# A macaron encoder block on eight cores: first weights in halves between the x tiles, squares on ScalarE, orders dealt anew up to the first Strassen pair

**Trace summary.** The page is one execution under the profiler, slowest core; times in us unless marked ns, Lnnn a source line. Parts: engine busy times, 40 slices in busy tenths (PEclk is TensorE's granted clock), DMA queues, the critical chain, the costliest instruction groups (busy, mean ns, idle before and its releaser), DMA issues.

```text
span 572.5 us, 9734 instructions; the slowest of 8 cores (567.0 to 572.5 us)
## 1 busy us (share of the span) xinstructions
PE 549.7 (96%) x4095; PEld 469.1 (82%) x4095; DVE 384.4 (67%) x486; ACT 209.9 (37%) x298; POOL 47.9 (8%) x31
## 2 busy tenths in 40 slices
PE   6899999799999999999999999999999999999976
PEld 6899999799999999999999999985887846533311
DVE  3988988798888979797988977562866473200000
ACT  5443804342444424242434423052833657120000
POOL 2311100000000000000000200050093200000000
PEclk8999999899999999999999999999999999999999
DMA  8942212821424241231424230399995979999995
GB/s 214 324 162 75 75 38 61 261 76 46 148 74 148 73 139 48 98 124 44 142 75 148 74 129 33 95 312 323 323 344 199 272 238 334 351 318 324 337 319 209
DMA packets 30923, 101.99 MB, mean 178 GB/s; under 512 B 3616, under 2 KB 5152, under 8 KB 30880
## 3 DMA queue, kind: packets, MB, share of 16 engines
q1 hardware_dynamic: 30336, 100.84, 53.6%
q10 hardware_dynamic: 544, 0.54, 0.3%
HBM read 100.56 MB, written 0.26 MB: 176 GB/s over the span
## 4 chain that ended last, share of the span: by engine, by line
PE 84%; DMA 8%; DVE 5%; issue 1%; ACT 1%; SPq 0%; DVEq 0%
PE ps L634 31%; PE ps L799 16%; PE ps L883 10%; PE ps L641 9%; DMA slot<-weights 8%; PE ps L763 3%; PE ps L648 3%; PE ps L941 2%; PE ps L1096 2%; PE ps L811 2%; DVE x_lo L1627 1%; PE ps L931 1%; PE ps L1067 1%; PE ps L1088 0%; DVE slot_lo L584 0%
## 5 line engine op out<-in xcount | busy, mean ns | idle before, releaser
L634 PE MATMUL ps<-xo_hi,slot_lo 128*128 128x264 f32 x288 | 82.0, 285 | 0.0
L634 PE MATMUL ps<-xo_hi,w_op_b 128*128 128x264 f32 x252 | 72.2, 287 | 3.4 <-DVE hid L1707 3.4
L634 PE MATMUL ps<-xo_lo,w_op_b 128*128 128x264 f32 x252 | 72.4, 287 | 0.0
L1674 DVE SCALAR_TENSOR_TENSOR h<-ps,h 128x528 f32<-128x528 f32 x80 | 56.0, 701 | 24.4 <-PE ps L799 17.4
L634 PE MATMUL ps<-xo_lo,w_op_a 128*128 128x264 f32 x252 | 71.6, 284 | 0.0
L634 PE MATMUL ps<-xo_hi,w_op_a 128*128 128x264 f32 x252 | 71.3, 283 | 0.0
L634 PEld LDWEIGHTS ps<-xo_hi,slot_lo 128*128 128x128 f32 x288 | 54.6, 190 | 0.0
L799 PE MATMUL ps<-hid_lo,down_hi 128*128 128x264 f32 x256 | 51.9, 284 | 0.0
L799 PE MATMUL ps<-hid_hi,slot_lo 128*128 128x264 f32 x256 | 51.9, 284 | 0.0
L799 PE MATMUL ps<-hid_hi,down_hi 128*128 128x264 f32 x256 | 51.6, 283 | 0.0
L634 PEld LDWEIGHTS ps<-xo_hi,w_op_b 128*128 128x128 f32 x252 | 48.2, 191 | 3.6 <-DVE hid L1707 3.6
(11 more groups left out here) (338 smaller groups left out, 1197.9 us busy)
## 6 DMA issues: line engine op xcount, KB each, us to landing
slot<-weights SPq DMA_DIRECT2D x164, 512.0 KB, 10.2
slot<-weights SPq DMA_DIRECT2D x19, 384.0 KB, 17.3
slot<-weights SPq DMA_DIRECT2D x8, 448.0 KB, 4.2
h<-xT SPq DMA_DIRECT2D x8, 264.0 KB, 9.1
m_k<-rot ACTq DMA_DIRECT2D x2, 264.0 KB, 10.3
na_bias<-bias SPq DMA_DIRECT2D x1, 416.0 KB, 10.5
slot<-weights SPq DMA_DIRECT2D x1, 256.0 KB, 15.3
out<-merged SPq DMA_DIRECT2D x1, 256.0 KB, 2.0
```

The costliest lines, as they stand in the source:

```text
L634: mm = nc.tensor.matmul(dst, x, y, start=first and n == 0, stop=last and n == 2)
L1674: stt(two(h[:, m, :]), banks(b), 0.5, two(h[:, m, :]), mul, add).then_inc(h_added, 1)
```

**Old kernel.**

| what | value |
|---|---|
| time, median of 2 | 574.05 us (573.36 to 574.73) |
| the profiled execution | 574.3 us, span 572.5 us (slowest core, core 6; cores 567.0 to 572.5) |
| TensorE busy | 549.7 us, 96% of the span |
| VectorE busy | 384.4 us, 67% |
| ScalarE busy | 209.9 us, 37% |
| GpSimd busy | 47.9 us, 8% |
| mean granted TensorE clock by core | 0.987 to 0.996 |
| chain that ended last | PE 84%, DMA 8%, DVE 5% |

**Computes.**

```
def rmsnorm(x, g):
    y = x * lax.rsqrt(jnp.mean(x * x, axis=-1, keepdims=True) + EPS)
    return y * g

def swiglu(x, w_gate, w_up, w_down):                 # 1024 -> 2816 -> 1024
    return (jax.nn.silu(x @ w_gate) * (x @ w_up)) @ w_down

h = concatenate([meta, x])                           # 16 + 512 tokens, 1024 wide, float32
h = h + 0.5 * swiglu(rmsnorm(h, ffn1_norm), ffn1_w_gate, ffn1_w_up, ffn1_w_down)
xn = rmsnorm(h, mix_norm); proj = xn @ w_in
...  # latent attention and 2-D neighbourhood attention, gated and merged, added to h
h = h + 0.5 * swiglu(rmsnorm(h, ffn2_norm), ffn2_w_gate, ffn2_w_up, ffn2_w_down)
return h[:, 16:]
```

**Patch.** The first two weight pieces are loaded in two halves each, placed between the x tiles, and their splits are made by halves as well; the gains are loaded through ScalarE's queue. The eight squares of x, of which GpSimd made four (and two sums), are all made by ScalarE and summed by VectorE. Their product n1 moves from before g1 to the middle of g1. The warm-up has 14 products for 12. The orders of ScalarE and VectorE are changed up to the first Strassen pair, and a2 goes ahead of d4.

```diff
-WARM_UP = 12
+WARM_UP = 14
+NORM_AT = 4
...
-FIRST_UNITS = ("d0 d1 d2 d3 a1 d4 a2 a6 a7 a5 d5 d6 d7 a4 a3 b1 b2 b6 b7 b5 b4 b3").split()
+FIRST_UNITS = ("d0 d1 d2 d3 a1 a2 d4 a6 a7 a5 d5 d6 d7 a4 a3 b1 b2 b6 b7 b5 b4 b3").split()
...
+        def split_parts(name, k):
+            c = SPLIT_NO[name]
+            return 2 * k + c + 1 if c < 2 else parts_until(c) + k + 1
...
-            sp.dma_start(gain[:], gains).then_inc(load_gain, 16)
-            for m in range(DK):
-                sp.dma_start(h[:, m, :], xT[m]).then_inc(load_x[m], 16)
-                if m < 2:
-                    load(m)
-            for c in (2, 3):
-                load(c)
+            load_tile(0)
+            first_half(0)
+            load_tile(1)
+            first_half(1)
+            load_tile(2)
+            load_tile(3)
+            second_half(0)
+            second_half(1)
+            load_tile(4)
+            load_tile(5)
+            load_tile(6)
+            load_tile(7)
+            load(2)
+            load(3)
...
+            def square_sums():
+                pe.wait_ge(ev("x_sq_summed"), 1)
+                for a in range(2):
+                    mm = nc.tensor.matmul(banks(PLAIN_BANKS["n1"])[:, a, :], ones[:], sq_sum[:, a * HALF:(a + 1) * HALF],
+                                          start=True, stop=True)
+                end(mm)
...
                 for k in range(DK):
+                    if name == "g1" and k == NORM_AT:
+                        square_sums()
                     mm = three_passes(banks(PLAIN_BANKS[name]), weight(name, k), x_tile(k), k == 0, k == DK - 1)
...
+            nc.scalar.dma_start(gain[:], gains).then_inc(load_gain, 16)
...
+            x_round(0)
+            split_hi("g0", 0)
+            x_round(1)
+            split_hi("u0", 0)
+            x_round(2)
+            x_round(3)
+            split_hi("g0", 1)
+            split_hi("u0", 1)
+            x_round(4)
+            x_square(0)
+            x_round(5)
+            x_square(1)
+            x_round(6)
+            x_round(7)
+            x_square(2)
+            x_square(3)
+            split_hi("g1")
+            x_square(4)
+            x_square(5)
+            x_square(6)
+            split_hi("u1")
+            x_square(7)
+            split_hi("g2")
+            root_of_squares()
             plain_silu(0)
             plain_silu(1)
...
+            split_lo("g0", 0)
+            x_rest(0)
+            x_rest(1)
+            split_lo("u0", 0)
+            x_rest(2)
+            x_rest(3)
+            split_lo("g0", 1)
+            split_lo("u0", 1)
+            x_rest(4)
+            x_rest(5)
+            add_square(1)
+            x_rest(6)
+            x_rest(7)
+            add_square(2)
+            add_square(3)
+            split_lo("g1")
+            add_square(4)
+            add_square(5)
+            add_square(6)
+            add_square(7)
+            split_lo("u1")
+            reciprocal_of_root()
             normed(0)
+            normed(1)
             scaled_gate(0)
-            normed(1)
-            scaled_gate(1)
-            plain_hid(0)
             normed(2)
             split_lo("g2")
+            scaled_gate(1)
+            normed(3)
+            plain_hid(0)
+            plain_hid(1)
             split_lo("u2")
-            plain_hid(1)
+            normed(4)
             hidden_lo(0, False)
             hidden_lo(0, True)
+            normed(5)
             split_lo("g3")
-            normed(3)
-            normed(4)
-            scaled_gate(2)
-            normed(5)
             normed(6)
             normed(7).then_inc(xo_normed, 1)
+            scaled_gate(2)
             split_lo("u3")
-            plain_hid(2)
...
         def _(gp):
 
-            for m in range(0, DK, 2):
-                gp.wait_ge(load_x[m], 16)
-                nc.gpsimd.tensor_tensor(x_sq[m][:], h[:, m, :], h[:, m, :], ALU.mult).then_inc(ev("x_sq_even"), 1)
-                if m % 4 == 2:
-                    gp.wait_ge(ev("x_sq_even"), m // 2 + 1)
-                    nc.gpsimd.tensor_tensor(x_sq[m][:], x_sq[m][:], x_sq[m - 2][:], ALU.add).then_inc(ev("x_sq_pair"), 1)
             gp.wait_ge(rstd_ready, 1)
```

More of the change, by code:

```diff
@@ L553, in piece_of, with split_hi @@
             return f"{'g' if x == 'a' else 'u'}{i}"
-        def split_hi(name):
+        def split_hi(name, only=None):
             raw, hi, _, before = split_place(name)
             c = SPLIT_NO[name]
-            if name[0] in "gud":
+            if only == 0:
+                nc.scalar.wait_ge(ev(f"half_loaded{c}"), 16)
+            elif name[0] in "gud":
                 arrived(nc.scalar, name)
@@ L569, in split_hi @@
                 job(nc.scalar, before)
-            for cols in parts(c):
+            for cols in parts(c)[0 if only is None else only:][:2 if only is None else 1]:
                 ins = nc.scalar.activation(hi[:, cols], raw[:, cols], ACT.Copy) if c < 2 else \
@@ L573, in split_hi, with split_lo @@
                 ins.then_inc(hi_done, 1)
-        def split_lo(name):
+        def split_lo(name, only=None):
             raw, hi, lo, _ = split_place(name)
@@ L581, in split_lo @@
             for k, cols in enumerate(parts(c)):
-                nc.vector.wait_ge(hi_done, parts_until(c) + k + 1)
+                if only is not None and k != only:
+                    continue
+                nc.vector.wait_ge(hi_done, split_parts(name, k))
                 ins = nc.vector.tensor_tensor(lo[:, cols], raw[:, cols], hi[:, cols], ALU.subtract) if c < 2 else \
@@ L589, in split_done @@
             c = SPLIT_NO[name]
-            eng.wait_ge(lo_done, parts_until(c + 1) if part is None else parts_until(c) + part + 1)
+            eng.wait_ge(lo_done, split_parts(name, part) if part is not None else parts_until(c + 1))
         def weight(name, k):
@@ L677, in load, with load_tile, first_half, second_half @@
                 sp.dma_start(slot_tiles[s][:, 0:width], weights[c, :, 0:width]).then_inc(loaded[s], 16)
-            sp.dma_start(gain[:], gains).then_inc(load_gain, 16)
-            for m in range(DK):
+            def load_tile(m):
                 sp.dma_start(h[:, m, :], xT[m]).then_inc(load_x[m], 16)
-                if m < 2:
-                    load(m)
-            for c in (2, 3):
-                load(c)
+            def first_half(c):
+                sp.dma_start(slot_tiles[SLOT[c][0]][:, 0:PIECE // 2], weights[c, :, 0:PIECE // 2]
+                             ).then_inc(ev(f"half_loaded{c}"), 16)
+            def second_half(c):
+                s = SLOT[c][0]
+                sp.dma_start(slot_tiles[s][:, PIECE // 2:PIECE], weights[c, :, PIECE // 2:PIECE]).then_inc(loaded[s], 16)
+            load_tile(0)
[12 more added lines that the diff above has]
+            load(3)
             sp.dma_start(mat[:], mats).then_inc(load_c, 16)
@@ L727, in _ @@
                     end(mm)
-            begin("n1")
[L730 to L735, removed]
+            def square_sums():
[4 more added lines that the diff above has]
+                end(mm)
+            begin("n1")
             def plain(name):
@@ L1273, in _, with x_round @@
             act.wait_ge(load_gain, 16)
-            for m in range(DK):
+            def x_round(m):
                 act.wait_ge(load_x[m], 16)
@@ L1277, in _, with x_square, root_of_squares @@
                                      ).then_inc(x_hi_done, 1)
[L1278 to L1288, removed]
+            def x_square(m):
+                nc.scalar.activation(x_sq[m][:], h[:, m, :], square).then_inc(ev("x_squared"), 1)
+            def root_of_squares():
+                job(act, "n1")
+                nc.scalar.activation(two(rms[:]), banks(PLAIN_BANKS["n1"]), root, bias=eps[:, 0:1], scale=1.0 / D
+                                     ).then_inc(ev("rms_read"), 1)
             def plain_silu(i):
@@ L1320, in silu_of @@
                 nc.scalar.activation(silu[:, c, :], silu[:, c, :], ACT.Silu).then_inc(silu_done, 1)
+            x_round(0)
[22 more added lines that the diff above has]
+            root_of_squares()
             plain_silu(0)
             plain_silu(1)
-            split_hi("g2")
             split_hi("u2")
             hidden_hi(0, False)
+            split_hi("g3")
             hidden_hi(0, True)
-            split_hi("g3")
+            split_hi("u3")
             plain_silu(2)
-            split_hi("u3")
             split_hi("d0")
-            for k in X_ORDER[0:2]:
-                xo_round(k)
             split_hi("d1")
-            plain_silu(3)
+            xo_round(X_ORDER[0])
+            xo_round(X_ORDER[1])
             split_hi("d2")
             split_hi("d3")
-            for k in X_ORDER[2:7]:
-                xo_round(k)
+            xo_round(X_ORDER[2])
+            plain_silu(3)
+            xo_round(X_ORDER[3])
+            xo_round(X_ORDER[4])
+            xo_round(X_ORDER[5])
+            xo_round(X_ORDER[6])
             hidden_hi(PLAIN - 1, False)
@@ L1624, in _, with x_rest @@
```

(36 more changed lines are left out.)

**Effect.** Run time went down by 0.52%.

The changed kernel takes 0.9948 of the time of the kernel before, 95% interval 0.9933 to 0.9962. On the 574.05 us of before that is 571.1 us, 3.0 us less. The forecast was 4.9 us less. The profiled execution took 571.86 us.

What follows compares the result with a forecast made beforehand. TensorE, busy 96% of the span, gains only where it waits or runs slowly, and VectorE can't keep all its lead. First down projection 4.9 us earlier, the rest shifts: 574.05 - 4.9 = 569.2 us, 8 in 10 between 566.3 and 571.8.

Steps and rivals of the forecast that it cites:

- The front of TensorE: Start to second gate tile: first product near 8.5 us, tile end near 27.4 for 32.8, TensorE 5.4 us ahead.
- The reciprocal: Reciprocal of the norm on VectorE: waits for a sum delayed by ACT's squares and additions, ends near 29 us for 31.57.
- VectorE packed tighter: VectorE from reciprocal to pair_lo_late: idle only some 3.7 of 36 us; same work packed tighter ends 4 to 5.5 earlier.
- The fetch after the last down tile: TensorE's 3.4 us stall on hid, behind weights fetched after the pair's last down tile, stays; its load hangs on that tile.

**Why the prediction was right in direction and wrong in size: the reciprocal did not move.**

The direction was right, and the size was not: 4.9 us less were forecast (569.2 us, with a range that ended at 571.8), and 3.0 us less were measured (ratio 0.9948, interval 0.9933 to 0.9962).

**Main cause of the outcome.** VectorE is busy for nearly all of the time from the reciprocal of the norm (it starts when ScalarE has taken the root of the summed squares) until the last remainder that the first down projection needs (pair_lo_late), and everything behind shifts with that. The change shortened this distance from 38.57 to 35.54 us and left the start of the reciprocal where it was, 27.54 us for 27.46 on the mean of the cores. Behind it TensorE ran as before, 2.95 us earlier on the mean. The distance needs both parts of the change. With the new front (halves, squares on ScalarE, and n1, the product that sums the squares, inside the second gate tile g1) and the old orders the kernel took 1.0027 of the time before: TensorE reached the third gate tile g2 early, stood 2.1 to 4.0 us for the remainder of its weight, and on six of the eight cores its granted clock was then 0.50 for a stretch. Moving that one remainder ahead brought the distance from 39.20 to 36.44 us, by an estimate 1.2 us of it because the clock stayed up there. With the new orders on the old front the distance was 37.95 us, and only TensorE's wait of 0.5 us for pair_lo_late was won.

**The front of TensorE: right, a little better than forecast.** The prediction let the first product start near 8.5 us, the clock stay up, the first two tiles end near 20.5 and g1 near 27.4 us. On the slowest core the first product started at 7.67 us, the granted clock was 1.00 from 10 to 15 us (2.4 GHz, for 0.50, which is 1.2 GHz, before) after a gap of 1.71 us ahead of the first product where it had been 3.19, the first two tiles ended at about 20.0 us, and g1 ended at 26.93 us (27.87 - 0.94). Before, g1 had ended at 33.06 us and not at the 32.8 that the prediction set against it, so the lead was 6.1 us for the 5.4 forecast. VectorE's remainders took 1.45 us for two without GpSimd, for 3.31. The clock stayed up on seven of the eight cores; on core 3, where the first product came after a gap of 2.35 us, it was 0.57 from 8 to 12 us.

**The reciprocal: the term that failed.** Its end was put near 29 us for 31.57, because squares and additions would delay the sum, and nothing else was thought to hold it. So 2.6 of the 4.9 us were to come from an earlier reciprocal, and 2.3 were left for tighter packing. The first came to nothing: the reciprocal ended at 31.30 us on the slowest core, 0.3 us earlier, and on the mean of the cores it started 0.1 us later than before. The second gave 3.0, and 2.6 lost less 0.7 won are the 1.9 us by which the forecast missed. The additions were not what held it, as the sum was through TensorE at 24.00 us. ScalarE came to the root only after it had rounded the weight g2, whose 512 KB landed 4.92 us after ScalarE was free, behind 0.97 MB of constants. The prediction had no term for this wait, and it was the change that put g2's rounding ahead of the root. On the mean of the cores the root started 1.8 us behind its input. Two runs show the cause. With the root ahead of g2's rounding the root followed its input at once on every core, the reciprocal started 1.1 us earlier on the mean, and the kernel took 0.9922 (0.9898 to 0.9946) of the time before, an interval that overlaps the changed kernel's. With g2 and u2 loaded ahead of the constants, and no order changed, the reciprocal started 1.8 us earlier, so it ended at 29.2 us, and the kernel took 569.89 us beside 574.94 (one run), 5.1 us less. In both the distance to pair_lo_late stayed at 35.55 us. The Trainium skill (PSUM — Partial Sum Buffer, Engine vs sequencer instructions) says that ScalarE's queue is strictly first in, first out. The trace agrees: the root stood 3.13 us behind a rounding that was of no use to it (24.00 to 27.13).

**VectorE packed tighter: right in kind, and more than forecast.** The prediction named VectorE as what would eat TensorE's lead, gave 3.7 us of idle time in 36 as what could be closed, and left 2.3 us of gain for it. On the slowest cores the idle time fell from 3.7 to 2.0 us (38.57 less 34.84 busy, 35.53 less 33.54), and busy time by 1.3, as less of it ran stretched beside GpSimd (three normed tiles in a row had taken 3.19 us, the same kind takes 0.76 each now). That is 3.0 us, and it is the whole gain. The forecast counted idle time alone; the busy time was a second source of which it said nothing.

**The fetch after the last down tile: right.** The prediction let TensorE's stall on a hidden tile, behind weights fetched after the last down tile, stay. It took 2.1 us on the slowest core for 3.4, but 2.09 us for 2.05 on the mean of the cores, and 3.4 and 3.7 on two others. It swallowed nothing of the gain.

**The halves.** Loading the first two weights in halves released the first product 1.5 us earlier than whole pieces, and brought nothing measurable at the end: with whole pieces the ratio was 0.9945 (0.9928 to 0.9961). The root's wait for g2 hid what they had won, 1.8 us at the product n1.

**What to carry to other kernels.**

When an engine is sped up at the start, look for the instruction that releases the next engine's long row of work, and read on its own engine what stands right ahead of it: here one rounding of a weight that had not landed held a root whose input was ready, and with it everything. An order that suits one pace of TensorE can cost more than it earns at another, so a new front and a new order have to be judged together; the single work that TensorE needs next goes first behind the release. A wait of TensorE can cost more than its length: read the granted clock behind it, core by core. And a landmark counts only if it lies on the way of the engine that sets the time: VectorE's last addition came 0.58 us earlier, and TensorE didn't. Compare landmarks core by core (reciprocal to pair_lo_late held within 0.06 us) where whole times differ by half a per cent.

**What the runs showed of the hardware that was not expected.**

**The clock behind a wait.** With the new front and the old orders TensorE stood for g2's remainder. On six cores (waits of 2.5 to 4.0 us) the granted clock was 0.50 for a stretch behind it, and the distance from the reciprocal to pair_lo_late was 39.35 to 39.43 us, 40.69 on the core where it was low for longer; on the two others (3.03 and 2.13 us) the clock stayed at 1.00, and the distance was 37.96 and 37.99. One such stretch cost 1.4 us. With g2's remainder moved ahead, five cores had one behind their wait for pair_lo_late (2.15 to 2.29 us), and the 24.4 us that follow took 25.9 to 26.0; the three others (1.67, 1.72 and 2.29 us) had none.

**GpSimd beside a row of VectorE's.** A GpSimd product that starts in the middle of a row of VectorE instructions with two SBUF inputs can wait for the whole row. In the changed kernel on core 4 the third scaled silu took 6.17 us (6.16 or 6.17 on every core); the others took 1.56 to 2.16. In the kernel before, whose VectorE has another order there, it took 1.79 us. GpSimd and then VectorE on the same core:

```profile
46.55 6.17 POOL L2162 TENSOR_TENSOR silu<-silu,rstd 128x528 f32<-128x528 f32 x1 [8.41 <-ACT silu L1328]
```

```profile
46.84 1.25 DVE L1814 TENSOR_TENSOR xo<-xo 128x1056 f32<-128x1056 f32 x1
48.01 1.22 DVE L596 TENSOR_TENSOR slot_lo<-slot,down_hi 128x1024 fp32r<-128x1024 f32 x1
49.15 1.25 DVE L1814 TENSOR_TENSOR xo<-xo 128x1056 f32<-128x1056 f32 x1
50.31 1.22 DVE L596 TENSOR_TENSOR slot_lo<-slot,down_hi 128x1024 fp32r<-128x1024 f32 x1
52.82 0.71 DVE L1715 TENSOR_TENSOR hid<-ps,silu 128x528 f32<-128x528 f32 x1 [1.29 <-POOL silu L2162]
```

VectorE kept its usual 1.22 and 1.25 us in this stretch, GpSimd ended only 1.2 us after VectorE's row had, and then VectorE waited 1.29 us for it. The Trainium skill (SBUF — State Buffer, Who interferes with whom) says that a VectorE instruction with two SBUF inputs and a GpSimd instruction that reads SBUF contend, and that the one that comes second blocks. The trace agrees, and shows that the block can last over four instructions and not just one. It can also go the other way in the same row: with the new orders on the old front the product started 0.29 us ahead of VectorE's next instruction on core 0 and took 6.17 us, and 0.48 us ahead of it on core 4, where the granted clock was lower, and took 1.75, while that instruction of VectorE took 2.39 us for 1.25. What this costs was not tried by itself.
